# First FFN layer with channels on the partitions instead of tokens, and another order at the end of the second one

## The diff under test

The 22 units of the first FFN layer are done by `channels` (step `NC`), which now also takes a tile of two banks, gate and up: the weights stand, 64 channels at a time, and the 64 prompt and 4 sample rows move together. The results have the channels on the partitions, as `aT` wants them, so the transposes and copies of `FT` are gone. The factor 1/rms, which was a scalar for each partition, is now one for each column: `X2` multiplies ones by the sum of squares (`spread`), lets TensorE add over the partitions, and leaves the factor on all partitions (`r2_bc`). `FE` becomes two multiplications by it on VectorE, silu on ScalarE and one multiplication into `aT`. The padding of `aT` is zeroed once by GpSimd. The steps `OE` 1 and `XT` 1 come ahead of the first FFN unit, which waits for both `XT`. At the end, the last three units of the second layer do prompt and sample part one after the other, unit by unit, and both `Y` steps follow.

```diff
@@ -136,17 +136,17 @@
     for i in range(NF):
         last = min(U_FI + 4 * i + 3, U_FO - 1)
         after.setdefault(last, []).append(("FE", i))
-        after.setdefault(last + 1, []).insert(0, ("FT", i))
-    whole = lambda u0, u1: [x for u in range(u0, u1) for x in [("NP", u), ("NS", u)] + after.get(u, [])]
+    rows = lambda u: [("NC", u)] if UNITS[u][0] == "ffi" else [("NP", u), ("NS", u)]
+    whole = lambda u0, u1: [x for u in range(u0, u1) for x in rows(u) + after.get(u, [])]
     st += whole(U_G, U_M)
 
     m, o, f, y = U_M, U_WO, U_FI, len(UNITS) - 3
     st += [("NP", m), ("NP", m + 1), ("M1", 0), ("NP", m + 2), ("NP", m + 3), ("M2", 0), ("NS", m), ("NS", m + 1), ("M1", 1), ("MT", 0)]
     st += [("NS", m + 2), ("NS", m + 3), ("M2", 1)]
     st += [("NP", o), ("NP", o + 1), ("MT", 1), ("NP", o + 2), ("NP", o + 3), ("NS", o), ("OE", 0), ("NS", o + 1), ("NS", o + 2), ("XT", 0), ("NS", o + 3)]
-    st += [("NP", f), ("OE", 1), ("NP", f + 1), ("XT", 1), ("NP", f + 2), ("X2",), ("NP", f + 3)] + [("NS", f + c) for c in range(KU)] + after[f + 3]
+    st += [("OE", 1), ("XT", 1), ("NC", f), ("NC", f + 1), ("X2",), ("NC", f + 2), ("NC", f + 3)] + after[f + 3]
     st += whole(f + KU, y)
-    st += [("NP", y), ("NP", y + 1), ("NP", y + 2), ("NS", y), ("Y", 0), ("NS", y + 1), ("NS", y + 2), ("Y", 1)]
+    st += [("NP", y), ("NS", y), ("NP", y + 1), ("NS", y + 1), ("NP", y + 2), ("NS", y + 2), ("Y", 0), ("Y", 1)]
     return st
...
@@ -169,12 +169,14 @@
 
 T_BANKS, S_BANKS, V_BANKS, PO_BANK = (3, 4), (2, 6), (1, 2, 6, 7, 4), 7
 SUM_BANK, LAST_BANK = 2, 5
-T_USES = ring_uses({"UT": 1, "PT": 1, "AT": 1, "YB": 1, "MT": 1, "XT": 1, "FT": 1}, T_BANKS)
+T_USES = ring_uses({"UT": 1, "PT": 1, "AT": 1, "YB": 1, "MT": 1, "XT": 1}, T_BANKS)
 S_USES = ring_uses({"PS": 1, "SC": 1, "SF": 1, "SO": 1, ("PV", 0): 1}, S_BANKS)
 PV_BANK = S_USES[("PV", 0)][1]
 
 
-PARTS = [(UNIT_ACC[st[1]][0], int(st[0] == "NS")) for st in STEPS if st[0] in ("U", "NP", "NS", "NC") and UNIT_ACC.get(st[1], (0, 0, 0))[2]]
+PART_COUNT = {name: len(parts) for name, parts in ACCS}
+parts_of = lambda st: range(PART_COUNT[UNIT_ACC[st[1]][0]]) if st[0] == "NC" else (int(st[0] == "NS"),)
+PARTS = [(UNIT_ACC[st[1]][0], n) for st in STEPS if st[0] in ("U", "NP", "NS", "NC") and UNIT_ACC.get(st[1], (0, 0, 0))[2] for n in parts_of(st)]
 ACC_USES, _read = {}, {}
 for _name, _parts in ACCS:
...
@@ -452,7 +455,9 @@
         prod = at("prod", [P, TQ, CW], F32, B + 4096)
         part = at("part", [P, WIDE], F32, B)
         both = at("both", [P, WIDE], F32, B + 3072)
-        hid = at("hid", [P, 2, WIDE], F32, B + 6144)
+        scaled = at("scaled", [P, 2, 2, KU * OWN], F32, B + 6144)
+        spread = at("spread", [P, 2, P], F32, B + 10496)
+        r2_bc = at("r2_bc", [P, OWN], F32, B + 11520)
 
         ps = ctx.enter_context(nc.psum_tensor("ps", [P, 8, 512], F32))
         s = Semaphores(lambda name: ctx.enter_context(nc.semaphore(name)))
@@ -577,8 +582,6 @@
                 n = KU * UC // len(ks) // 2
                 if first and need:
                     pe.wait_ge(s.acc_read[b], need)
-                if first and u >= U_FI + 2 * KU and u < U_FO:
-                    pe.wait_ge(s.f_hid, 2 * ((u - U_FI) // KU - 1))
                 for i, k in enumerate(ks):
                     for j in range(4):
                         w = w_raw[:, SLOT[u], 2 * i + j // 2] if n == UC else w_raw[:, SLOT[u], i, FC * (j // 2):FC * (j // 2) + FC]
@@ -611,16 +614,24 @@
 
             def channels(u, rows_):
                 name, first, done = UNIT_ACC[u]
-                _, b, need, _ = ACC_USES[name][0]
                 ks = UNITS[u][1]
-                if first and need:
-                    pe.wait_ge(s.acc_read[b], need)
+                if first and U_FI + 2 * KU <= u < U_FO:
+                    pe.wait_ge(s.f_hid, (u - U_FI) // KU - 1)
+                n = KU * UC // len(ks) // len(ACC_USES[name])
+                w = w_raw[:, SLOT[u]].rearrange("p k c -> p (k c)")
                 for i, k in enumerate(ks):
-                    for c in range(UC // DH):
-                        r0, c0 = DH * (c % 2), OWN * (c // 2)
-                        last = pe.matmul(ps[r0:r0 + DH, b, c0:c0 + OWN], w_raw[:, SLOT[u], i, DH * c:DH * c + DH], rows_[:, k, 0:OWN],
-                                         start=(first and i == 0 and c < 2), stop=(done and i == len(ks) - 1), skip_group_check=True)
-                last.then_inc(s.acc_done if done else s.unit_used, 1)
+                    for part, (_, b, need, _) in enumerate(ACC_USES[name]):
+                        if first and i == 0 and need:
+                            pe.wait_ge(s.acc_read[b], need)
+                        w0 = n * (i * len(ACC_USES[name]) + part)
+                        for c in range(n // DH):
+                            r0, c0 = DH * (c % 2), OWN * (c // 2)
+                            last = pe.matmul(ps[r0:r0 + DH, b, c0:c0 + OWN], w[:, w0 + DH * c:w0 + DH * c + DH], rows_[:, k, 0:OWN],
+                                             start=(first and i == 0 and c < 2), stop=(done and i == len(ks) - 1), skip_group_check=True)
+                        if done and i == len(ks) - 1:
+                            last.then_inc(s.acc_done, 1)
+                if not done:
+                    last.then_inc(s.unit_used, 1)
 
             def add_squares(column, sums, wanted, n):
 
@@ -729,27 +740,28 @@
                         pe.wait_ge(s.att_ready, 2)
                     elif m == "o":
                         pe.wait_ge(*t_emptied(("MT", 0)))
-                    elif u < U_FI + KU - 1 and m == "ffi":
-                        pe.wait_ge(s.h2_ready, u - U_FI + 1)
-                    elif u == U_FI + KU - 1:
-                        pe.wait_ge(*t_emptied(("XT", 0)))
-                    elif u == U_FI + KU:
-                        pe.wait_ge(s.out_std, 3)
                     elif m == "ffo":
-                        pe.wait_ge(*t_emptied(("FT", ks[0] // KU)))
+                        if u == U_FO:
+                            pe.wait_ge(s.zeroed, 7)
+                        pe.wait_ge(s.f_hid, ks[0] // KU + 1)
                     prompt_rows(u, ROWS_OF[m])
                 elif what == "NC":
                     u, = a
                     pe.wait_ge(*raw_landed(u))
-                    pe.wait_ge(s.own_ready, 1)
-                    channels(u, hq)
+                    m = UNITS[u][0]
+                    if m == "in":
+                        pe.wait_ge(s.own_ready, 1)
+                    elif u == U_FI:
+                        for n in range(2):
+                            pe.wait_ge(*t_emptied(("XT", n)))
+                    elif u == U_FI + KU:
+                        pe.wait_ge(s.out_std, 3)
+                    channels(u, ROWS_OF[m])
                 elif what == "NS":
 
                     u, = a
                     if u == U_WO:
                         pe.wait_ge(*t_emptied(("MT", 1)))
-                    elif u == U_FI:
-                        pe.wait_ge(*t_emptied(("XT", 1)))
                     sample_rows(u, ROWS_OF[UNITS[u][0]])
                 elif what == "RT":
                     pe.wait_ge(s.ld_std, 16 * 4)
@@ -780,18 +792,12 @@
                     pe.wait_ge(s.x1_ready, n + 1)
                     transposes(st, lambda out: [(out[:, P * c:P * c + P], x1[:, UC * n + P * c:UC * n + P * c + P], 0, P) for c in range(4 - 2 * n)])
                 elif what == "X2":
-                    add_squares((SUM_BANK, 8), ss_1, 3, 0)
-                    add_squares((SUM_BANK, 8), ss_1, 4, 1).then_inc(s.out_sums, 1)
+                    pe.wait_ge(s.ss_spread, 2)
+                    pe.matmul(ps[:, SUM_BANK, 8:8 + TQ], spread[:, 0], same[:, 0, 0:TQ], start=True, stop=True)
+                    pe.matmul(ps[:, SUM_BANK, 8 + TQ:8 + OWN], spread[:, 1], same[:, 1, 0:NT], start=True, stop=True).then_inc(s.out_sums, 1)
                 elif what == "Y":
                     n, = a
                     add_squares((LAST_BANK, 0), ss_y, n + 5, n).then_inc(s.out_sums, 1)
-                elif what == "FT":
-
-                    i, = a
-                    pe.wait_ge(s.f_hid, 2 * i + 2)
-                    n = 4 if i < NF - 1 else 2
-                    transposes(st, lambda out: [(out[:, P * c:P * c + P], hid[:, i % 2, P * c:P * c + P], 0, P) for c in range(n // 2)]
-                               + [(out[:, P * c + TQ:P * c + P], hid[TQ:P, i % 2, P * c:P * c + P], TQ, TQ) for c in range(n // 2, n)])
                 elif what == "PS":
                     p, = a
                     pe.wait_ge(*acc_emptied("q"))
@@ -1032,7 +1038,8 @@
                         act.wait_ge(s.x1_ready, n + 1)
                         act.wait_ge(s.out_sq, n + 2)
                         act.activation(junk[:, 0:cols.stop - cols.start], x1[:, cols], ACT.Square, accum_out=ss_1[:, n:n + 1]).then_inc(s.out_sq, 1)
-                    roots(r_2, (SUM_BANK, 8), 3, 0, 2)
+                    act.wait_ge(s.out_sums, 3)
```

(58 more changed lines are left out.)

## The program it belongs to

```python
def rms_norm(x, g):
    y = x * lax.rsqrt(jnp.mean(x * x, axis=-1, keepdims=True) + EPS)
    return y * g

...
    x = x + rms_norm(merged @ w_o, g_post_mix)
    hf = rms_norm(x, g_pre_ffn) @ w_ffn_in
    ff = (jax.nn.silu(hf[..., :D_FF]) * hf[..., D_FF:]) @ w_ffn_out
    x = x + rms_norm(ff, g_post_ffn)
```

## The kernel as it stood

| | us |
|---|---|
| median of 3 runs | 234.98 (234.38 to 236.86) |
| profiled execution, slowest core's time | 236.1 |
| its span in the profile (core 1) | 234.3 |
| spans of the 8 cores | 229.7 to 234.3 |
| TensorE busy | 227.0 (97%) |
| VectorE / ScalarE / GpSimd busy | 88.9 / 71.5 / 33.0 |
| moved by DMA | 70.82 MB, mean 302 GB/s |

### Profiler output for the unedited kernel

One profiled execution on the slowest core, in us unless ns is written; L12 is line 12 of the kernel. 1 busy time (PEld: TensorE's weight loads), 2 busy tenths in 40 slices (PEclk: granted clock), 3 DMA queues, 4 the chain that ended last, 5 costly groups with the idle time before them and its releaser, 6 DMA issues.

```text
span 234.3 us, 5343 instructions; the slowest of 8 cores (229.7 to 234.3 us)
## 1 busy us (share of the span) xinstructions
PE 227.0 (97%) x2384; PEld 128.1 (55%) x2384; DVE 88.9 (38%) x122; ACT 71.5 (31%) x144; POOL 33.0 (14%) x34
## 2 busy tenths in 40 slices
PE   8799999999899999999999999999999999999993
PEld 8699996578688354444434343433433436444331
DVE  0499388699997075710123042202020202100003
ACT  2697198711012228631201414201010202310011
POOL 1000048888860000001000000000000000000000
PEclk9889999999999999999999999999999999999999
DMA  6999999999999999999999999999999999999101
GB/s 123 274 315 322 329 334 321 316 334 343 331 320 334 326 344 310 327 342 310 283 317 354 319 354 331 343 343 329 344 340 337 341 330 327 312 337 347 78 3 67
DMA packets 12670, 70.82 MB, mean 302 GB/s; under 512 B 1904, under 2 KB 2596, under 8 KB 5352
## 3 DMA queue, kind: packets, MB, share of 16 engines
q1 hardware_dynamic: 11096, 66.15, 85.4%
q0 software_dynamic: 1408, 4.20, 5.4%
q10 hardware_dynamic: 144, 0.14, 0.4%
HBM read 69.54 MB, written 0.93 MB: 301 GB/s over the span
## 4 chain that ended last, share of the span: by engine, by line
PE 94%; DMA 3%; ACT 1%; issue 0%; DVE 0%
PE ps L585 37%; PE ps L608 18%; PE ps L549 11%; PE ps L708 10%; PE ps L678 5%; PE ps L560 4%; DMA xw<-x_w 3%; PE ps L621 2%; PE ps L801 2%; PE ps L812 1%; PE ps L694 1%; PE ps L824 1%; PE ps L628 1%; PE ps L845 1%; PE ps L855 0%
## 5 line engine op out<-in xcount | busy, mean ns | idle before, releaser
L585 PE MATMUL ps<-w_raw,hfT 128*32 128x512 f32 (+1 forms) x384 | 42.0, 559 | 0.0
L1279 DVE SCALAR_TENSOR_TENSOR hid<-ps,small,silu_f 64x256 f32<-64x256 f32 (+2 forms) x12 | 7.1, 590 | 49.0 <-PE ps L608 29.5
L608 PE MATMUL ps<-w_raw,hfT 128*32 128x256 f32 (+1 forms) x384 | 22.5, 361 | 0.0
L585 PE MATMUL ps<-w_raw,aT 128*32 128x512 f32 x176 | 20.6, 593 | 0.0
L585 PEld LDWEIGHTS ps<-w_raw,hfT 128*32 128x32 f32 x384 | 11.6, 110 | 16.0 <-issue 12.1
L608 PEld LDWEIGHTS ps<-w_raw,hfT 128*32 128x32 f32 x384 | 12.2, 110 | 14.5 <-issue 10.2
L1052 ACT ACTIVATE silu_f<-ps,small 64x256 f32<-64x256 f32 (+2 forms) x12 | 6.6, 548 | 31.4 <-PE ps L585 27.8
L1104 DVE TENSOR_TENSOR og<-ps,late 128x512 f32<-128x512 f32 (+1 forms) x4 | 2.2, 558 | 35.6 <-ACT junk L898 35.6
L585 PE MATMUL ps<-w_raw,hq 128*32 128x512 f32 x128 | 15.6, 598 | 0.0
L1293 POOL DMA_INDIRECT keys<-cache_k,idx x8 | 15.1, 1890 | 2.4 <-issue 2.4
L1073 DVE TENSOR_TENSOR w_lo<-w_raw,w_hi 128x2048 fp32r<-128x2048 f32 x6 | 13.6, 2277 | 3.5 <-ACT w_hi L873 3.5
(11 more groups left out here) (175 smaller groups left out, 327.9 us busy)
## 6 DMA issues: line engine op xcount, KB each, us to landing
w_raw<-w_units SPq DMA_DIRECT2D x57, 1024.0 KB, 16.2
xw<-x_w SPq DMA_DIRECT2D x8, 516.0 KB, 11.4
late<-g_post SPq DMA_DIRECT2D x2, 256.0 KB, 6.3
u_out<-uT SPq DMA_DIRECT2D x1, 256.0 KB
late<-x_own SPq DMA_DIRECT2D x1, 256.0 KB
y_out<-yy SPq DMA_DIRECT2D x1, 256.0 KB
consts<-consts SPq DMA_DIRECT2D x1, 235.5 KB, 14.2
k_out<-k_own SPq DMA_DIRECT2D x1, 136.0 KB
```

What stands on the lines that cost most here:

```text
L585: last = pe.matmul(ps[TILE * j:TILE * j + TILE, b, 0:n], rows_[:, k, TILE * (j % 2):TILE * (j % 2) + TILE], w, start=(first and i == 0), s ...
L608: last = pe.matmul(out, rows_[:, k, TQ:ROW], w, start=(first and i == 0 and b != b_p), stop=(done and i == len(ks) - 1), skip_group_check= ...
L1279: dve.scalar_tensor_tensor(out=out, in0=bank[TQ:P, 0:cols.stop - cols.start], scalar=r_2[TQ:P, n:n + 1], in1=silu_f[TQ:P, i % 2, cols], op ...
```

## Timing with the edit

Run time went up by 7.9%.

The changed kernel takes 254.85 us (median of 10 runs) against 234.96 us before. The ratio is 1.079, 95% interval 1.074 to 1.084; it is taken from the fast runs alone, those in which neither die fell behind the other at a lower clock. It is slower by some 19 us where 8.5 less were forecast.

A forecast was written before the change was run, and what follows sets the result against it. TensorE sets the end until the change removes its backlog, then weight loads bound the kernel: 9.5 us earlier less 0.8 us of tail is 8.7 us, 234.98 to 226.3 us; predicted 226.5 us, 8 in 10 between 223.8 and 230.0.

The forecast's parts named there:

- The sum: Whole kernel: 9.5 us earlier at the last matmul less 0.8 us of tail is 8.7 us, 234.98 to 226.3 us.
- the cost of a unit in the new form: First FFN layer: 2.04 us a unit instead of 2.58, 0.54 us less each, 12 us over 22 units.
- the weights' landing bounds the rest: Second FFN layer: from near 187 loads bound the kernel; last unit lands near 218.1, its work ends at 220.7 us.
- The rival that was named: Second FFN layer: waiting TensorE falls to 1.2 GHz, 5.2 us a unit, kernel about 249 us; slower by over 1% 0.04.
- TensorE's busy time in this layer: First FFN layer: 12 us less from cheaper units and some 4.4 us from transposes gone, together 16 us.
- The bubble ahead of the layer: Before the first FFN layer: TensorE stands from 138.4 for about 3 us while both parts of x1 are turned and scaled.
- The tail: Behind the last matmul: prompt sum and root stand ahead of the sample rows' ones, some 0.8 us more.

## Review

### Why the prediction was wrong

**The main cause.** In the first FFN layer the changed kernel is bound by the supply of TensorE's instructions. A unit of weights needs 128 of them instead of 64. They come in blocks of 256 (16 KB), and while the weight loads keep the DMA engines at 332 GB/s a block starts only about 7.2 us after the last, whether TensorE needs 4.0 us for it or 5.6. The eleven blocks take 75 us, in 23.8 of which TensorE stands idle, and on a core whose second layer ran at full clock (core 2) this layer took 12.9 us more than before. Two runs show that it is the instructions: the old form with the matmuls of this layer cut in two, 128 instructions a unit and nothing else changed, took 253.2 us against 234.8; and the changed kernel with three quarters of the weight bytes left out from the fifth unit on took 223.1 us, its instructions the same and its pauses all but gone. On six of the eight cores of the profiled execution, the slowest among them, a second loss came on top: the granted clock was 0.81 in the second layer, which took 34.8 us there instead of 29.7.

**The step that failed.** The sum had no term for the supply of instructions: it put it at nothing, without a reason. The prediction took the cost of a unit in the new form, 2.04 us, from one unit of the q projection and multiplied it by 22. As execution time it was right: in the changed kernel two units take 4.00 us at full clock. As a rate that lasts it was wrong. The q projection has two units, with other matmuls between them, and so never used up a block at that speed. The page before showed how many blocks there were, in its queue of instruction packets (19 of them, 0.31 MB): a block lasted TensorE some 10 us in this layer, and the change asked for one in 4. That 7.2 us would be the least beside the weight loads, no row of before showed. It also reckoned that the layer would become so fast that the weights' landing bounds the rest. Instead TensorE started the second layer at 213.7 us, where the prediction had 187, and less than two of the 57 units still had to come (61 GB/s over 28.55 us is 1.7 MB): it fell further behind the loads instead of gaining on them.

**The rival that was named.** The prediction feared that TensorE, waiting for loads in the second layer, would fall to 1.2 GHz there, a unit cost 5.2 us and the kernel take 249 us. It did not wait for loads there, and on two cores the granted clock of that layer was 1.00 or close to it. On the other six it was 0.81, with TensorE busy throughout: a unit took 3.15 us instead of 2.58, 5.1 us more for the layer on the slowest core. What brought the clock down to 0.81 is not shown; with the old form cut in two the second layer ran at 1.00 or close to it on every core. In the first layer the clock fell for short stretches between pauses (0.91 on average on core 2), and a block then took 5.4 to 5.6 instead of 4.0 us; the pause behind it was shorter in return, and blocks still started some 7 us apart, so that it cost little there. That the kernel is slower came in the main from a cause that the prediction didn't have; that its 249 us lies near the measured time is luck.

**What was right.** With three quarters of the loads left out the first layer took 45.9 us, where 44.9 and a few matmuls for the sums were forecast: the time of the matmuls was right. In the changed kernel itself TensorE's busy time in this layer fell from 62.1 to 51.2 us, 11 us where 16 were forecast; four blocks that ran in part at 1.2 GHz account for the rest. The bubble ahead of the layer, forecast at 3 us, measured 3.2 (TensorE ended the projection before it at 135.5 and began at 138.7).

**The tail.** Forecast 0.8 us longer; 0.5 us on core 2, 4.68 instead of 4.16. The new order alone, in the kernel before, gave 0.9998 (0.9957 to 1.0039): too small to measure.

**What stays open.** Why full DMA engines hold a block back. Of the 7.2 us from block to block, 4.7 pass before the packet with the next block's instructions starts, 1.1 are its transfer and 1.4 pass until TensorE goes on; half idle engines shorten the first part alone, to 1.0 to 2.8 us. Limiting the weight loads of the changed kernel to two under way cut their time to land from 16.4 to 6.8 us, but this part only from 4.7 to 3.7 and the spacing from 7.2 to 6.1, so the loads queued in front are not most of it. The page "DMA: Bandwidth & Descriptors" of the Trainium skill says in "Queues, rings and completion order" that each DMA engine goes round the queues it has work for, a whole packet at a time. That the depth did so little fits that, and no run here shows how a block waits its turn. The clock of 0.81 in the second layer is open too, and whether the pauses have a part in it.

### What to carry to other kernels

Before splitting matmuls into smaller ones, count instructions as a rate: matmul records plus weight loads in a stage, over 256, times the spacing at which blocks come there (7 us here beside a full weight stream, under 4 us beside a half idle one). If that exceeds the stage's time, the stage is bound by its instructions, however short each one is. The price of a form measured on a few hundred instructions doesn't contain this; a pause marked "issue" that returns every 128 records and ends 1.0 to 1.6 us after an instruction packet has landed is its sign.

### What the runs showed of the hardware

- Beside weight loads the fetch of instructions is slow: blocks of 256 instructions 7.2 us apart at 332 GB/s, 3.9 us at 134 GB/s. A block's packet started 4.1 to 5.3 us after TensorE had entered the block before it in the one case, 1.0 to 2.8 us in the other.
- with float32 matmuls of 128 x 128 weights and 68 moving columns TensorE was busy for 100% of a window, and the granted clock stood at 0.50 in it and in the whole layer, over 150 us; the 64-channel form, begun behind the same bubble, fell too on core 1 of the changed kernel (5.64 us for its first 128 records), and was back 10 us later (4.00 us for 128 records).
- Two halves of 64 channels cost 2.04 us a unit, one of 128 channels 6.8 us at 1.2 GHz, 3.4 at 2.4 GHz by estimate (half of the 6.8).
- Six of the eight cores ran the changed kernel's second layer at a granted clock of 0.81 with TensorE busy throughout, and a unit of it took 3.15 us instead of 2.58.
